# Weight matrices stored chunk by chunk in a two-layer decoder trunk with PEER experts

## The diff under test

The host reorders each weight matrix so that a chunk is one contiguous block in which a partition's data are contiguous too; the kernel loads chunk i as one tile. Chunks, their order, sizes and destinations in SBUF are the same. The 1 MB chunks of `hy_w_in`, `hy_w_out`, `mla_w_out` and `peer_w_q` had four runs of 2 KB per partition and have one of 8 KB; `mla_w_down` had two runs of 2816 bytes and has one of 5632; `mla_w_q_up` (6 KB) and `mla_w_kv_up` (8 KB) had one run and keep it.

```diff
--- before.py
+++ after.py
@@ -275,23 +275,24 @@
 
         chunks = []
 
-        def w_rows(w, k0, nk, c0, nc_):
-            return w[k0 * P:(k0 + nk) * P, c0:c0 + nc_].rearrange("(k p) n -> p k n", p=P)
+        def w_tile(w, i, nk):
+
+            return w[i].rearrange("p (k n) -> p k n", k=nk)
 
         for u in range(UNITS):
             if layer_of(u) == 0:
                 for n in IN_ORDER:
-                    chunks += [(w_rows(a["hy_w_in"], k, 4, n * BANK, BANK), u, f"in{n}") for k in (0, 4)]
+                    chunks += [(w_tile(a["hy_w_in"], 2 * n + i, 4), u, f"in{n}") for i in range(2)]
                 for n in range(2):
-                    chunks += [(w_rows(a["hy_w_out"], k, 4, n * BANK, BANK), u, f"out{n}") for k in (0, 4, 8, 12)]
+                    chunks += [(w_tile(a["hy_w_out"], 4 * n + i, 4), u, f"out{n}") for i in range(4)]
             else:
-                chunks += [(w_rows(a["mla_w_down"], k, 2, 0, DOWN), u, "down1") for k in range(0, KD, 2)]
-                chunks += [(w_rows(a["mla_w_q_up"], k, 1, 0, MH * QKD), u, "qn1") for k in range(QR // P)]
-                chunks += [(w_rows(a["mla_w_kv_up"], k, 1, 0, MH * 2 * NOPE), u, "v1") for k in range(KVR // P)]
+                chunks += [(w_tile(a["mla_w_down"], i, 2), u, "down1") for i in range(KD // 2)]
+                chunks += [(w_tile(a["mla_w_q_up"], i, 1), u, "qn1") for i in range(QR // P)]
+                chunks += [(w_tile(a["mla_w_kv_up"], i, 1), u, "v1") for i in range(KVR // P)]
                 for n in range(2):
-                    chunks += [(w_rows(a["mla_w_out"], k, 4, n * BANK, BANK), u, f"out{n}") for k in (0, 4)]
+                    chunks += [(w_tile(a["mla_w_out"], 2 * n + i, 4), u, f"out{n}") for i in range(2)]
             for n in range(4):
-                chunks += [(w_rows(a["peer_w_q"][layer_of(u)], k, 4, n * BANK, BANK), u, f"q{n}") for k in (0, 4)]
+                chunks += [(w_tile(a["peer_w_q"][layer_of(u)], 2 * n + i, 4), u, f"q{n}") for i in range(2)]
 
 
 
@@ -1192,6 +1193,14 @@
     }
 
 
+def in_chunks(w, nk, cols):
+
+
+    rows_, n = w.shape
+    t = w.reshape(rows_ // (nk * P), nk, P, n // cols, cols).transpose(3, 0, 2, 1, 4)
+    return np.ascontiguousarray(t).reshape(-1, P, nk * cols)
+
+
 def kernel(x, norm_mix, norm_ffn, hy_w_in, gm_v_norm, gm_w_s, gm_b_s, ret_norm, hy_w_out,
            mla_w_down, mla_q_norm, mla_w_q_up, mla_kv_norm, mla_w_kv_up, mla_w_out,
            peer_w_q, peer_sub_keys, peer_u, peer_v, final_norm):
@@ -1201,11 +1210,11 @@
     c = np.ascontiguousarray
     arrays = {
         "x": c(x).reshape(BLOCKS * P, D), "norm_mix": c(norm_mix), "norm_ffn": c(norm_ffn),
-        "hy_w_in": c(hy_w_in)[0], "gm_v_norm": c(gm_v_norm), "ret_norm": c(ret_norm), "hy_w_out": c(hy_w_out)[0],
+        "hy_w_in": in_chunks(c(hy_w_in)[0], 4, BANK), "gm_v_norm": c(gm_v_norm), "ret_norm": c(ret_norm), "hy_w_out": in_chunks(c(hy_w_out)[0], 4, BANK),
         "gm_w_sT": c(np.transpose(c(gm_w_s)[0], (2, 0, 1))), "gm_b_sT": c(np.transpose(c(gm_b_s)[0])),
-        "mla_w_down": c(mla_w_down)[0], "mla_q_norm": c(mla_q_norm), "mla_w_q_up": c(mla_w_q_up)[0],
-        "mla_kv_norm": c(mla_kv_norm), "mla_w_kv_up": c(mla_w_kv_up)[0], "mla_w_out": c(mla_w_out)[0],
-        "peer_w_q": c(peer_w_q),
+        "mla_w_down": in_chunks(c(mla_w_down)[0], 2, DOWN), "mla_q_norm": c(mla_q_norm), "mla_w_q_up": in_chunks(c(mla_w_q_up)[0], 1, MH * QKD),
+        "mla_kv_norm": c(mla_kv_norm), "mla_w_kv_up": in_chunks(c(mla_w_kv_up)[0], 1, MH * 2 * NOPE), "mla_w_out": in_chunks(c(mla_w_out)[0], 4, BANK),
+        "peer_w_q": np.stack([in_chunks(w, 4, BANK) for w in c(peer_w_q)]),
         "peer_keysT": c(np.transpose(c(peer_sub_keys).reshape(LAYERS * 2, NKEYS, P), (2, 0, 1))),
         "peer_uv": c(np.stack([c(peer_u).reshape(LAYERS * N_EXPERTS, D), c(peer_v).reshape(LAYERS * N_EXPERTS, D)], axis=1)
                      ).reshape(LAYERS * N_EXPERTS, 2 * D),
```

## What the kernel has to compute

```python
def peer(h, w_q, sub_keys, u_tab, v_tab):
    ...
    qry = (xt @ w_q).reshape(t, PEER_HEADS, 2, PEER_HALF)
    scores = jnp.einsum('thpd,pkd->thpk', qry, sub_keys).astype(jnp.float32)
    top_s, top_i = lax.top_k(scores, PEER_TOPK)
    ...
    def block(inp):
        xb, eb, gb = inp
        act = jax.nn.gelu(jnp.einsum('td,thkd->thk', xb, u_tab[eb]), approximate=False)
        return jnp.einsum('thk,thkd->td', gb * act, v_tab[eb])

def reference(...):
    for layer in range(DEPTH):
        h = rmsnorm(x, norm_mix[layer])
        if layer % 2 == 0:
            x = x + gmlp_retention_mixer(h, hy_w_in, ..., hy_w_out)
        else:
            x = x + mla(h, mla_w_down, mla_q_norm, mla_w_q_up, mla_kv_norm, mla_w_kv_up, mla_w_out)
        h = rmsnorm(x, norm_ffn[layer])
        x = x + peer(h, peer_w_q[layer], peer_sub_keys[layer], peer_u[layer], peer_v[layer])
    return rmsnorm(x, final_norm)
```

## The kernel as it stood

| | |
|---|---|
| median of 3 runs | 1729.96 us (1723.4 to 1742.99) |
| profiled execution | 1726.85 us, span 1725.1 us |
| mean granted TensorE clock | 0.874 |
| busy: TensorE / VectorE / GpSimd / ScalarE | 1306.0 / 1115.0 / 635.3 / 318.5 us |
| moved | 660.43 MB, mean 383 GB/s |
| picks' queue (q0) | 539.34 MB, 77.3% of the 16 DMA engines' span |
| weights' queue (q1) | 120.40 MB, 18.7% |

### One profiled run, no edit

How to read it: one execution, slowest core, us unless ns; L and a number is a source line. 1 busy time by engine, 2 the same in 40 slices (tenths; PEclk the granted TensorE clock), 3 DMA queues, 4 the chain that set the end, 5 groups by cost and what they waited for, 6 DMA issues and landing times.

```text
span 1725.1 us, 10790 instructions
## 1 busy us (share of the span) xinstructions
PE 1306.0 (76%) x3104; PEld 595.9 (35%) x3104; DVE 1115.0 (65%) x2502; ACT 318.5 (18%) x773; POOL 635.3 (37%) x530
## 2 busy tenths in 40 slices
PE   7988797787786666886788666787788666676666
PEld 3444343343332223443334223444344222222222
DVE  1114767663558996646646999656557999666565
ACT  0212032111112122212111122213111212111111
POOL 1001222442324434434433443434433544455452
PEclk9998798998898878888989788998899787888888
DMA  9936999998999999999999999999999999999995
GB/s 360 387 132 221 393 387 390 396 410 347 416 410 403 358 367 399 411 415 419 415 415 412 388 363 404 391 413 420 412 416 410 378 371 365 414 422 418 403 418 244
DMA packets 130523, 660.43 MB, mean 383 GB/s; under 512 B 10432, under 2 KB 10704, under 8 KB 64416
## 3 DMA queue, kind: packets, MB, share of 16 engines
q0 software_dynamic: 74576, 539.34, 77.3%
q1 hardware_dynamic: 55888, 120.40, 18.7%
HBM read 658.65 MB, written 1.05 MB: 382 GB/s over the span
## 4 chain that ended last, share of the span: by engine, by line
PE 37%; DMA 34%; DVE 22%; issue 5%; ACT 1%; POOL 1%; SPq 0%; DVEq 0%; POOLq 0%
DMA rows<-in_peer_uv,experts 23%; PE moe L657 18%; PE ring L405 16%; DVE rows L1145 7%; DMA w_ring<-in_peer_w_q 5%; DMA w_ring<-in_hy_w_in 5%; DVE x L1128 4%; DMA w_ring<-in_hy_w_out 1%; DVE work L1018 1%; DVE work L1091 1%; DVE work L1089 1%; DVE side_e L1094 1%; ACT diag L828 1%; POOL rows L371 1%; PE ring L398 1%
## 5 line engine op out<-in xcount | busy, mean ns | idle before, releaser
L657 PE MATMUL moe<-rows,diag 128*128 128x512 f32 x1536 | 823.4, 694 | 333.3 <-ACT diag L828 333.2
L371 POOL DMA_INDIRECT rows<-in_peer_uv,experts x512 | 627.3, 1225 | 1052.7 <-PE moe L657 615.6
L1145 DVE CUSTOM_DVE_ANT_0 rows<-rows,h 128x1024 f32<-128x1024 f32 x512 | 616.5, 1224 | 394.8 <-DMA rows<-in_peer_uv,experts 393.2
L657 PEld LDWEIGHTS moe<-rows,diag 128*128 128x128 f32 x1536 | 334.0, 224 | 797.5 <-issue 403.3
L405 PE MATMUL ring<-w_ring,work 128*128 128x512 f32 x608 | 291.8, 635 | 45.9 <-DMA w_ring<-in_hy_w_in 19.7
L821 ACT ACTIVATE gelus<-dots 128x4 f32<-128x4 f32 x128 | 26.3, 205 | 953.0 <-DVE dots L1145 953.0
L405 PEld LDWEIGHTS ring<-w_ring,work 128*128 128x128 f32 x608 | 121.9, 204 | 202.2 <-issue 160.9
L1128 DVE SCALAR_TENSOR_TENSOR x<-rows,pick_w,x 128x1024 f32<-128x1024 f32 x128 | 164.0, 1281 | 0.0
L828 ACT ACTIVATE diag<-ident,pick_w 128x128 f32<-128x128 f32 x384 | 126.2, 391 | 138.7 <-DVE pick_w L1156 137.6
L669 ACT ACTIVATE work<-ring 128x512 f32<-128x512 f32 (+2 forms) x128 | 70.1, 580 | 251.0 <-PE ring L405 220.9
L405 PE MATMUL ring<-rows,work 128*128 128x512 f32 x160 | 72.5, 611 | 1.9 <-ACT work L669 1.2
(11 more groups left out here) (121 smaller groups left out, 584.8 us busy)
## 6 DMA issues: line engine op xcount, KB each, us to landing
w_ring<-in_peer_w_q SPq DMA_DIRECT2D x32, 1024.0 KB, 21.8
w_ring<-in_hy_w_in SPq DMA_DIRECT2D x24, 1024.0 KB, 15.9
rows<-in_hy_w_in SPq DMA_DIRECT2D x16, 1024.0 KB, 14.6
w_ring<-in_hy_w_out SPq DMA_DIRECT2D x12, 1024.0 KB, 17.1
rows<-in_peer_uv,experts POOLq DMA_INDIRECT x512, 9.7
w_ring<-in_mla_w_out SPq DMA_DIRECT2D x8, 1024.0 KB, 27.6
w_ring<-in_mla_w_down SPq DMA_DIRECT2D x8, 704.0 KB, 11.6
w_ring<-in_mla_w_q_up SPq DMA_DIRECT2D x6, 768.0 KB, 11.2
```

The source lines that it names most:

```text
L371: pool.indirect_dma_start(rows[:, slot, :], None, a["peer_uv"], bass.IndirectOffsetOnAxis(experts[:, u % 2, p:p + 1], 0)).then_inc(rows_la ...
L657: last = nc.tensor.matmul(moe[:, c * BANK:(c + 1) * BANK], diag[:, group % 2, k, :], rows[:, slot, D + c * BANK:D + (c + 1) * BANK], start ...
L1145: last = nc.vector.tensor_tensor_reduce(out=rows[:, slot, 0:D], in0=rows[:, slot, 0:D], in1=h[:, u % 2, :], scale=1.0, scalar=0.0, op0=ALU ...
```

## On the chip

Faster: a run takes 1.7% less time than it did.

| | before | after |
|---|---|---|
| median of 6 runs | 1731.57 us | 1701.58 us (1698.76 to 1704.58) |
| ratio | | 0.983, 95% interval 0.9804 to 0.9855 |
| profiled execution | 1726.85 us | 1702.78 us |
| span | 1725.1 us | 1701.0 us |
| weights' queue: packets, share of 16 engines | 55888, 18.7% | 18000, 17.3% |

The account below looks back on a forecast made before the run. The prediction took the kernel to be bound by its transfers over most of the span. It summed 9 us (rate), 10 (share between queues) and 1 (opening) to 20 of 1730 us, so 1710 us, 1686 to 1729 in 8 cases of 10.

Parts of the forecast that it names:

- faster by over 1%: Outcome for the whole kernel: time falls by more than 1%, chance 0.54, against 0.39 within 1% and 0.07 slower.
- The term of the share: Windows from 200, 290 and 380 us: equal packets give weights nearer half the engines, winning back about 10 of 14 us.
- The term of the rate: Loads after 173 us, some 69 MB: 8 KB packets move faster than 2 KB ones, 8 to 15 us, taken as 9.
- its other bound: Loads after 173 us: if a lone 2 KB load goes at 387 GB/s, 69 MB x (1/387 - 1/422) is 15 us.
- stretches bound by VectorE: Where VectorE is 29 of 30 us busy, only 358 to 373 GB/s move; the change gives them nothing.
- The opening: Start of the kernel, said to be bound by TensorE: a gain of about 1 us.
- The way to a slower kernel: Weights take picks' turns in bursts, VectorE and TensorE starve just ahead of VectorE-bound stretches: 1735 us; slower given 0.07.

Follow-up runs that it names:

- run 634: Not a follow-up run: a load with one run of contiguous bytes per partition took SyncE a median of 634 ns to issue, against 2662 ns with four.

## Review

### Why the prediction was right, and which terms were too small

The change made the 2 KB packets of the weights 8 KB long, and the kernel went from 1731.57 to 1701.58 us, a ratio of 0.983 (0.9804 to 0.9855). The forecast was 1710 us, with 1686 to 1729 as the range and faster by over 1% as the likeliest case. Its sum was 9 us by rate, 10 us by the share between the queues, 1 us in the opening; the causes were the right ones, and the first two terms were sized too small. The picks are GpSimd's gathers of expert rows, in 8 KB packets on a queue of their own; the work runs in four units, and the mixer of the next unit runs beside the picks of the one before it. TensorE serves both in the order of its program: it waits for weights, and it frees the picks' row slots. A group is four picks.

- **Main cause: the size of the weights' packets, and by it their share of turns beside the picks.** Each DMA engine sent about one packet of weights for one of picks. With 2 KB against 8 KB the weights got 91 GB/s and the picks 324; with 8 KB both, 201 and 221. In its profile the kernel before has 83.4 us in which TensorE waited for weights and freed no slots, and the DMA engines ran dry in part of them: 20.0 us of idle between the 1st and the 28th group of picks before, 6.8 after. TensorE's waits were down to 5.6 us. With packets left at 2 KB but every second load of unit 1 on a second queue, the kernel took 1718.99 us, a ratio of 0.9932 (0.9901 to 0.9962): the turns alone brought 11 us.
- **The term of the share: 10 us forecast, 13 measured in the first unit's picks, and more later.** The forecast took three windows of 30 us in which the DMA engines ran dry (346, 358 and 352 GB/s) for 14 us and counted on 10 of them; the same windows ran at 421 to 422 after, and 13.2 us of idle went. It left out unit 3's query weights: with 2 KB packets their load brought 4.7 to 8.0 us of idle near 1300 us in four other kernels (contiguous chunks with 2 KB packets, 8 KB for unit 1's mixer alone, and two with part of unit 1's loads on a second queue), 1.4 and 1.7 in the two with 8 KB, and 0.6 in the one profile that the forecast was read from, so that the forecast could not have seen it. With all weights but unit 1's mixer at 8 KB the kernel took 1718.24 us, 14 less than before, where 5 to 10 had been expected without this stall.
- **The term of the rate: 9 us forecast, 14 measured in transfer time.** The step that failed was pricing the weights by a window taken for one with both streams, as if as many bytes of picks as of weights moved in it (138 MB x (1/412 - 1/422) = 8 us). That window, 350 to 380 us, holds next to no weights (queue, packets, MB, share; q0 are the picks, q1 the weights):

```profile
q0 software_dynamic: 1679, 12.26, 100.0%
q1 hardware_dynamic: 65, 0.11, 1.0%
```

So its 412 GB/s are picks alone, and windows of picks alone scatter (422 before and 400 after, both from 1520 us). A window with both, 230 to 260 us, moved 412 GB/s too:

```profile
q0 software_dynamic: 1290, 9.39, 75.9%
q1 hardware_dynamic: 1471, 2.95, 26.0%
```

That is 3.2 bytes of picks to one of weights, and with that ratio the same sum is 69 MB x 4.2 x (1/412 - 1/422), 17 us. The stretch with 2 KB packets alone had the price: 387 GB/s, against 423 after, and 69 MB at those two is 15 us, the value that the forecast worked out as its other bound and gave little weight. From the packets' sizes, transfer time fell by 8.2 us between the 1st and the 28th group and by 6.1 after it.

- **Whether the later part of it reached the end.** From the 28th to the 112th group the profile pair has 6.1 us less of transfer time and 5.8 more of idle, 975.7 and 975.6 us in all. But the same four other kernels, with 2 KB packets there, took 979.9 to 983.7 us, and one more with 8 KB took 971.2; by the means of the five and the two, 7.0 us were won, 5.6 of them transfer time. So it likely did reach the end, and the profile of the kernel before was a short one in this stretch. The forecast had said that stretches bound by VectorE would give nothing; near 1400 us, where VectorE is busy for 27 to 29 of 30 us, they move 356 to 379 GB/s after and moved 364 to 378 before, so no gain is seen in them.
- **The opening: 1 us forecast, 1.5 measured** (VectorE's first add of a row at 196.8 and at 195.3 us), within the scatter of single profiles: 196.5 to 198.2 in three others with 2 KB packets in the opening, 196.7 in one with 8 KB. TensorE bounds it: 32 matmuls of it take 13.7 us in both, at the full clock.
- **The way to a slower kernel, weights that take the picks' turns and starve VectorE and TensorE of rows, did not come about.** The picks did lose turns, 324 to 221 GB/s, while weights were loading, but for a shorter time per load (9.2 us to landing for the query weights in place of 21.8), and VectorE's wait for rows went only from 393 to 406 us.
- **That the chunks are contiguous in HBM had no part.** With contiguous chunks but packets of 2 KB the kernel took 1734.81 us, a ratio of 1.002 (0.9992 to 1.0048).
- **The place counts.** With 8 KB packets for only the 28 mixer loads that run beside the first unit's picks, the kernel took 1712.72 us, 20 of the 30 us; their transfer time is an estimated 6 us, and 13.4 us of idle went.

What stays open: each kernel has one profile, so the split of the 30 us by stretch is known to a few microseconds only; the last stretch, which has no weights in it, took 0.8 us more after. Nor was it tried whether packets of 4 KB, or a second queue together with 8 KB packets, would do.

### What to carry to other kernels

Where two DMA queues are busy together, compare the sizes of their packets: here the two shared the turns and not the bytes, 91 GB/s for 2 KB packets beside 324 for 8 KB. If an in-order engine waits for the queue with the small packets, the other queue's buffers are held too and the DMA engines run dry. Look for windows in which the DMA share falls under 1 although the kernel is bound by transfers, and ask which load TensorE waits for there. The price per byte is read where one kind of packet moves alone, and before a window is taken for a mixed one, the bytes of each queue in it are looked up. The waits themselves are no measure of the gain: 78 of 83 us of TensorE's waits went, and with them 13.2 us of idle DMA beside the first unit's picks, since only the stretches in which the DMA engines idled could be won; about half of the 30 us is the cheaper transfer of the same bytes.

### What the runs showed of the hardware beyond that

- A packet took 10.7 ns plus its bytes at 27.2 GB/s on its engine, from 1 KB to 8 KB within 3 ns; in streams of one kind, packets of 2 KB gave 387 GB/s over 16 engines, those of 8 KB 422.
- Two queues fed by SyncE and ScalarE do not add bandwidth (410 GB/s in all with both at 2 KB beside the picks, 413 with one), but they do add turns: 139 GB/s for the weights in place of 91.
- Issuing a load of four runs per partition took SyncE a median of 2662 ns for the loads into `rows` at the opening, of one run 634 ns; most later issues took 0.4 to 0.5 us in both. Later issues of 2.1 to 6.4 us came with three loads still in flight. As the loads were issued earlier, their median time to landing in the opening grew, from 14.6 to 27.0 us, with no loss: it is time in the queue.
